# Hybrid encoder layer: a quarter of the output projection is computed inside the attention steps

### What does this kernel compute?

```python
h = rms_norm(x, mix_norm_g[l])
proj = h @ w_in[l]
aq, ak, av, hq, hf, hi, hg = jnp.split(proj, PROJ_SPLITS, axis=-1)
...
attn_out = chunked_band_attention(aq, ak, av, attn_rel_bias[l])   # softmax over 9 chunks of 64
...
ro = hgrn2_chunkwise(rq, rk, rv, jnp.log(f).reshape(shp))
ro = rms_norm(ro, hgrn_out_norm_g[l]) * jax.nn.silu(hg.astype(jnp.float32).reshape(shp))
hgrn_out = ro.reshape(B, S, HGRN_WIDTH).astype(x.dtype)
x = x + jnp.concatenate([attn_out, hgrn_out], axis=-1) @ w_out[l]
```

### What was edited?

For each of the eight row tiles, the part of the first column half that comes from the recurrent output (k tiles 4 to 7, 12 products) moves from the output projection into attention. A fill has two steps: in its first, four transposes of the recurrent output into PSUM bank 7, which ScalarE and VectorE split into high and low parts; in its second, six products ahead of the first transpose of probabilities and six ahead of the second. VectorE then adds the sum to x. Fills begin at steps 6, 8, ..., 20. The second column half still takes the recurrent output's transposes of the output stage, so those stay.

Bank 7 now belongs to the fills, so the transposes of q, k and the reciprocals go to bank 6, which the values also use, with waits for it. GpSimd takes two jobs from VectorE: the scaling of q and k by their norms (for pairs 1 to 3) and the normalising of the attention output (for pairs 0 to 2). The weights of the output projection are loaded and split in another order, and two of the splits stand at the end of attention.

```diff
-NORM_AT = ((6, 8), (5, 7))
...
+OUT_PIECES = ((2, 0), (3, 0), (2, 1), (3, 1), (0, 0), (1, 0), (0, 1), (1, 1))
+
+
+FILL_STEP = tuple(6 + 2 * t for t in range(TT))
+FILL_PARTS = {(1, 0): (0, 1), (1, 1): (2, 3)}
+SHARED, FILL_BANK = 6, 7
+
+
+def weight_slot(m):
+
+    return slot(P_OUT + (m - P_OUT) % 2) if m >= P_OUT + 4 else slot(m)
...
+            def out_pieces(first):
+                for i in range(first, first + 4):
+                    q, h = OUT_PIECES[i]
+                    piece(P_OUT + i, 0, wo[q][:, :, h * HALF:(h + 1) * HALF], 2)
...
             load_v(0)
+            sp.wait_ge(ro_stored, 16 * HH)
+            for g in range(2):
+                rows = slice(4 * (1 - g), 4 * (1 - g) + 4)
+                sp.dma_start(cath[:, rows, :], ro_d.rearrange("(t p) c -> p t c", p=P)[:, rows, :])\
+                  .then_inc(cat_loaded[g], 16)
             load_v(1)
-            out_pieces(1)
+            out_pieces(4)
...
+                pe.wait_ge(qkT_ready, 4 + in_shared["halves"])
+                if in_shared["rcps"]:
+                    pe.wait_ge(rcp_ready, 2 * in_shared["rcps"])
                 for q, (t, n, c0) in enumerate(parts):
-                    b = 6 * HALF + q * P
+                    b = SHARED * HALF + q * P
...
+            def turn_half(p, n, w, place):
 
                 if p >= 2 and n == 0:
                     pe.wait_ge(rcp_ready, 2 * (p - 2) + 2)
+                pe.wait_ge(outT_ready, 2 * (w - 3 + place) + 2)
+                in_shared["halves"] += 1
                 pe.wait_ge(qk_normed, 2 * p + n // 2 + 1)
                 pe.wait_ge(qkT_ready, 4 * p + n)
                 for t in range(4):
-                    mm = pe.transpose(ps[:, 7 * HALF + t * P:7 * HALF + (t + 1) * P],
+                    mm = pe.transpose(ps[:, SHARED * HALF + t * P:SHARED * HALF + (t + 1) * P],
...
+            def turn_fill(t):
+
+                if t in (0, 4):
+                    pe.wait_ge(cat_loaded[t // 4], 16)
+                if t:
+                    pe.wait_ge(fill_added, t)
+                b = FILL_BANK * HALF
+                for k in range(4):
+                    mm = pe.transpose(ps[:, b + k * P:b + (k + 1) * P],
+                                      cath[:, CAT_ORDER[t], k * P:(k + 1) * P], ident[:, :])
+                mm.then_inc(fill_turned, 1)
+
+            def fill(w, place):
+
+                for t, first in enumerate(FILL_STEP):
+                    if (w, place) == (first, 0):
+                        turn_fill(t)
+                    for k in FILL_PARTS.get((w - first, place), ()):
+                        if k == 0:
+                            pe.wait_ge(fill_ready, t + 1)
+                            if t == 0:
+                                pe.wait_ge(split_lo, P_OUT + 2)
+                        s, c0 = slot(P_OUT + k // 2), (k % 2) * HALF
+                        a = [fhi[:, t % 2, k * P:(k + 1) * P], (flo0, flo1)[t % 2][:, k * P:(k + 1) * P]]
+                        b = [v[:, s, c0:c0 + HALF] for v in (whi, wlo)]
+                        mm = three(bank(FILL_BANK), a, b, k == 0, k == 3)
+                        if k == 3:
+                            mm.then_inc(fill_done, 1)
...
                 if w == STEPS:
                     turn_cat(0)
                     turn_cat(1)
+                halves(w, 0)
+                fill(w, 0)
                 if 1 <= w <= STEPS:
                     turn(2 * w - 2)
-                halves(w, 0)
                 if w == STEPS + 1:
                     turn_cat(2)
                 if w >= 2:
                     values(w - 2)
+                fill(w, 1)
                 if 1 <= w <= STEPS:
                     turn(2 * w - 1)
                 halves(w, 1)
...
+            for t in range(TT):
+                pe.wait_ge(hT_ready if t else hT_hi_ready, TT * R_CAT + t + 1)
+                if t == 2:
+                    pe.wait_ge(outT_ready, NV)
+                if t == 3:
+                    pe.wait_ge(rcp_ready, 2 * PAIRS + 2)
+                if t >= 4:
+                    pe.wait_ge(x_added, t - 3)
+                dst = bank(4 + t % 4)
+                if t == 0:
+                    pe.wait_ge(split_lo, P_OUT + 6)
+                    ab = [out_operands(CAT_ORDER[0], 0, k) for k in range(4)]
+                    mm = late_tokens(dst, [a for a, _ in ab], [b for _, b in ab], 0,
+                                     lambda: pe.wait_ge(hT_ready, TT * R_CAT + 1))
+                else:
+                    for k in range(4):
+                        mm = three(dst, *out_operands(CAT_ORDER[t], 0, k), k == 0, k == 3)
+                        if t == TT - 1 and k == 1:
                             mm.then_inc(piece_used, 1)
-                    if ab:
-                        mm = late_tokens(bank(4), [a for a, _ in ab], [b for _, b in ab], 0,
-                                         lambda: pe.wait_ge(hT_ready, TT * R_CAT + 1))
-                    mm.then_inc(row_done, 1)
-                    if h == 0 and t + 4 < TT:
-                        turn_cat(t + 4)
-                    if h == 1 and t >= 1:
-                        turn_tile(R_FFN2, t - 1)
+                mm.then_inc(row_done, 1)
+                if t + 4 < TT:
+                    turn_cat(t + 4)
+            for t in range(TT):
+                pe.wait_ge(x_added, 8 + t - 3)
+                order = (4, 5, 6, 7, 0, 1, 2, 3) if t < TT - 1 else range(KT)
+                for n, k in enumerate(order):
+                    if t == 0 and k in (0, 2):
+                        pe.wait_ge(split_lo, P_OUT + 6 + k // 2 + 1)
+                    mm = three(bank(4 + t % 4), *out_operands(t, 1, k), n == 0, n == KT - 1)
+                    if t == TT - 1 and k in (1, 3, 5):
...
+            def fill_hi(t):
+
+                act.wait_ge(fill_turned, t + 1)
+                if t == 0:
+                    for s in range(2):
+                        act.wait_ge(proj_stored[s], 64 * 7)
+                if t >= 2:
+                    act.wait_ge(fill_done, t - 1)
+                act.activation(fhi[:, t % 2, :], bank(FILL_BANK), ACT.Copy).then_inc(fill_hi_ready, 1)
+
             take_qk(1, 2)
             for v in range(NV + 4):
+                if v < NV - NU:
+                    for n in (1, 3):
+                        if TURN_QK_AT[n][2] == v % NU:
+                            take_half(v // NU + 1, n)
                 if 2 <= v < NV + 2 and by_scalar(v - 2):
                     take_turned(v - 2)
+                if v // 2 in FILL_STEP and v % 2 == 0:
+                    fill_hi(FILL_STEP.index(v // 2))
...
+                if v in (NV - 2, NV - 1):
+                    act.wait_ge(fill_done, TT)
+                    split(P_OUT + 4 + v - (NV - 2))
...
+            def fill_lo(t):
+
+                dve.wait_ge(fill_hi_ready, t + 1)
+                dve.tensor_tensor((flo0, flo1)[t % 2][:, :], bank(FILL_BANK), fhi[:, t % 2, :].bitcast(F32),
+                                  ALU.subtract).then_inc(fill_ready, 1)
+
+            def fill_add(t):
+
+                dve.wait_ge(fill_done, t + 1)
+                dst = xs[:, CAT_ORDER[t], 0:HALF]
+                dve.tensor_tensor(dst, bank(FILL_BANK), dst, ALU.add).then_inc(fill_added, 1)
...
-                early = v == NORM_AT[0][0]
-                if early:
-                    copy_turned(v - 2)
-                    norm_qk(v // NU + 1, 0)
                 if v == NV - 2:
                     keep_rcp(PAIRS - 1, 0)
                 if v < NV:
                     maxima(v)
                 if v == 1:
                     read_out(HH - 1)
-                if 2 <= v < NV + 2 and not by_scalar(v - 2) and not early:
+                if NU <= v < NV and v % NU == 4:
+                    keep_rcp(v // NU - 1)
+                if v % 2 and v // 2 - 1 in FILL_STEP:
+                    fill_add(FILL_STEP.index(v // 2 - 1))
+                if v % 2 == 0 and v // 2 in FILL_STEP:
+                    fill_lo(FILL_STEP.index(v // 2))
+                if 2 <= v < NV + 2 and not by_scalar(v - 2):
                     copy_turned(v - 2)
+                if v in (NV, NV + 1):
+                    split(P_OUT + 4 + v - NV)
                 if v < NV - NU:
...
-                    if v % NU == 4:
-                        keep_rcp(p)
-                    if v % NU in (10, 11):
-                        norm_out(p, v % NU - 10)
...
+                    if p:
+                        pool.wait_ge(qk_rstd, n + 1)
+                        v = (qin, kin)[w].rearrange("p t (h d) -> p (t h) d", d=DH)
+                        r = rsq[:, w, :].unsqueeze(2).to_broadcast([P, 16, DH])
+                        pool.tensor_tensor(v, v, r, ALU.mult).then_inc(qk_normed, 1)
...
+            def norm_out(p):
+
+                pool.wait_ge(row_loaded, 32 * (p + 1))
+                pool.wait_ge(outT_ready, NU * (p + 1))
+                for g in range(2):
+                    cols = slice(HALF * (1 - g), HALF * (1 - g) + HALF)
```

(164 more changed lines are left out.)

21 lines of the change are left out of this document (9 added, 12 removed).

### Where does the old version spend its time?

One profiled execution on the slowest core, in us unless ns is written; L12 is line 12 of the kernel. 1 busy time (PEld: TensorE's weight loads), 2 busy tenths in 40 slices (PEclk: granted clock), 3 DMA queues, 4 the chain that ended last, 5 costly groups with the idle time before them and its releaser, 6 DMA issues. The chain is left out here.

```text
span 1875.7 us, 24370 instructions
## 1 busy us (share of the span) xinstructions
PE 1861.4 (99%) x9112; PEld 1539.6 (82%) x9112; DVE 1126.4 (60%) x1601; ACT 674.7 (36%) x1037; POOL 405.5 (22%) x319
## 2 busy tenths in 40 slices
PE   9999999999999999999999999999999999999999
PEld 8888888888888888888888677888888888888887
DVE  6966666665556631157667874477666666655564
ACT  7432333323333533211223773363232332333332
POOL 2043422242103110002211410001334223411030
PEclk9999999999999999999999999999999999999999
DMA  5355445446866433334332630233554544368663
GB/s 183 112 197 188 149 154 178 143 149 229 326 198 195 135 118 119 132 127 135 137 126 87 203 83 13 73 107 113 197 195 141 177 155 164 129 251 304 219 195 135
DMA packets 225724, 298.63 MB, mean 159 GB/s; under 512 B 15601, under 2 KB 122297, under 8 KB 225618
## 3 DMA queue, kind: packets, MB, share of 16 engines
q1 hardware_dynamic: 211136, 264.32, 41.5%
q0 software_dynamic: 6272, 18.14, 2.9%
q10 hardware_dynamic: 8210, 14.75, 2.0%
HBM read 208.23 MB, written 92.59 MB: 160 GB/s over the span
## 5 line engine op out<-in xcount | busy, mean ns | idle before, releaser
L744 PE MATMUL ps<-hThi,whi 128*128 128x512 f32 x888 | 347.1, 391 | 0.2 <-DVE hid L1776 0.2
L745 PE MATMUL ps<-hTlo,whi 128*128 128x512 f32 x888 | 346.1, 390 | 0.0
L746 PE MATMUL ps<-hThi,wlo 128*128 128x512 f32 x888 | 346.1, 390 | 0.0
L744 PE MATMUL ps<-whi 128*128 128x512 f32 x616 | 240.4, 390 | 0.0
L745 PE MATMUL ps<-wlo,whi 128*128 128x512 f32 x616 | 240.1, 390 | 0.0
L746 PE MATMUL ps<-whi,wlo 128*128 128x512 f32 x616 | 240.0, 390 | 0.0
L744 PEld LDWEIGHTS ps<-hThi,whi 128*128 128x128 f32 x888 | 166.8, 188 | 34.9 <-issue 0.9
L746 PEld LDWEIGHTS ps<-hThi,wlo 128*128 128x128 f32 x888 | 166.8, 188 | 34.7
L745 PEld LDWEIGHTS ps<-hTlo,whi 128*128 128x128 f32 x888 | 166.8, 188 | 33.9
L744 PE MATMUL ps<-hXhi,whi 128*128 128x512 f32 x480 | 187.2, 390 | 0.9 <-issue 0.9
L1748 DVE TENSOR_TENSOR wlo<-raw,whi 128x512 fp32r<-128x512 f32 x176 | 128.8, 736 | 98.1 <-ACT whi L1298 98.1
(11 more groups left out here) (223 smaller groups left out, 2816.5 us busy)
## 6 DMA issues: line engine op xcount, KB each, us to landing
hid_scratch<-hid SPq DMA_DIRECT2D x132, 256.0 KB, 3.3
raw<-ffn_w_gate SPq DMA_DIRECT2D x44, 512.0 KB, 3.8
raw<-ffn_w_up SPq DMA_DIRECT2D x44, 512.0 KB, 4.9
wdb<-ffn_w_down SPq DMA_DIRECT2D x44, 512.0 KB, 4.1
wd_scratch<-wdb SPq DMA_DIRECT2D x88, 256.0 KB, 4.4
raw<-hid_scratch SPq DMA_DIRECT2D x80, 256.0 KB, 2.7
rawx<-hid_scratch SPq DMA_DIRECT2D x74, 256.0 KB, 2.8
raw<-w_in SPq DMA_DIRECT2D x28, 512.0 KB, 5.1
```

The source lines that it names most:

```text
L744: pe.matmul(dst, ahi, bhi, start=first, stop=False, skip_group_check=onto)
L745: pe.matmul(dst, ahi, blo, start=False, stop=False, skip_group_check=onto)
L746: return pe.matmul(dst, alo, bhi, start=False, stop=last, skip_group_check=onto)
```

### How fast was the old version?

| | before |
|---|---|
| time, median of 3 runs | 1878.41 us (1877.81 to 1878.97) |
| span of the profiled execution | 1875.7 us |
| granted TensorE clock, mean | 1.000 |
| PE busy, whole span | 1861.4 us (99%) |
| DVE busy | 1126.4 us (60%) |
| ACT busy | 674.7 us (36%) |
| POOL busy | 405.5 us (22%) |

### Did it help?

The edit hardly moved the run time (+0.43%).

| | time, median | ratio to before, 95% interval |
|---|---|---|
| before, beside it on the chip | 1877.86 us (1877.55 to 1878.97) | |
| changed | 1886.24 us (1885.66 to 1886.33) | 1.0043 [1.0031, 1.0054] |

The change makes the kernel slower by 8.4 us. The two profiled executions differ by 8.8 us (1875.7 and 1884.5). In both, TensorE's granted clock is 1.000.

What follows compares the result with a forecast made beforehand. TensorE was taken to bound attention and the output stage. Transposes 3.5, stalls 8, less 2.5 idle, plus 1 made +10 us, cut to +8 for absorbed stall: 1886 us, range 1880 to 1892.

Steps and rivals of the forecast that it cites:

- The products cost the same in either place, net nothing.: 96 moved products, about 0.23 us each: 22 us taken from the output stage and 22 us given to attention.
- The doubled transposes cost 3.5 us.: Fills need their own transposes of the recurrent output, eight groups of 0.43 us; the output stage keeps its own: +3.5 us.
- VectorE has no slack in a step; a fill puts ScalarE's copy and the low part ahead of the unit's copy and the maxima.: In a fill's first step VectorE waits for ScalarE's copy, makes the low part (about 0.7 us), then copies and makes maxima.
- 0.8 us in five fills, 1.4 us in three: 8 us.: Stall in fills: 0.8 us in five where VectorE copies the unit, 1.4 us in three where ScalarE first does: +8 us.
- a lump of 1 us: Shared bank 6, extra splits at attention's end and a shorter first output tile together add perhaps 1 us.
- 2.5 us of idle time go, the rest adds 1 us, and the long second steps absorb 2 us.: TensorE's idle time may give 2.5 us, smaller costs add 1 us; stall absorbed in second steps lowers +10 to +8.
- The 2.6 us that were counted: TensorE's idle time in attention from step 6 on, busy 75.4 of 78.0 us: all that can be filled.
- The 2 us of absorbed stall: Long second steps absorb some stall, so the sum of +10 us was forecast as +8.
- Off the path: The jobs given to GpSimd were said to be off the path; no time was counted for them.

### Why was the prediction right, with the stall too large and the wait for the shared bank left in a lump?

The forecast was 1886 us, slower; the measured time is 1886.24 us. The direction and the mechanism were right, and the exact hit owes something to errors that cancel. Measured by the steps the sum is 3.4 us for the doubled transposes, 5.6 us of new waits and 1.1 us of slower products, less 1.9 us of idle time used: 8.2 us.

**The main cause.** TensorE bounds attention, so moving products into it saves nothing, and the fills add two things there. One is a second set of transposes: put alone into the kernel before they cost 3.2 us. The other is 5.6 us of new waits in the fill's steps, from VectorE's order of work: with the low part of the fill's operand made behind the maxima 4.5 us of the time go (4.1 us by the steps), and with the reciprocals copied ahead of the maxima as well another 1.6 us (1.5 us by the steps). In steps 8 and 14 both orders hold the step, one nearly as long as the other, so the two figures are for these edits in this order. With both, the kernel is at 1880.16 us, 2.2 us over before. Against the new waits stand 1.9 us of old idle time that the fills did use: steps 6 to 21 with both orders changed take 92.9 us, less 22.9 for the products (2.86 us in each of eight fills) and 3.4 for the transposes is 66.5, against 68.4 before.

**"The products cost the same in either place, net nothing."** Nearly. A fill's twelve products take 2.86 us in attention (step 19 takes 6.78 us after and 3.92 us before), and a row tile became 2.72 us shorter in the output stage: 0.14 us a fill, 1.1 us in all, that the prediction didn't have. A stream of these large products starts slowly behind work of another kind. Here in a fill, behind the scores, then in the output stage, behind four transposes:

```profile
1062.99 0.50 PE L772 MATMUL ps<-whi,fhi 128*128 128x512 f32 x1
1063.33 0.40 PE L773 MATMUL ps<-wlo,fhi 128*128 128x512 f32 x1
1063.56 0.40 PE L774 MATMUL ps<-whi,flo 128*128 128x512 f32 x1
...
1174.85 0.49 PE L772 MATMUL ps<-whi,hThi 128*128 128x512 f32 x1
1175.17 0.39 PE L773 MATMUL ps<-wlo,hThi 128*128 128x512 f32 x1
1175.40 0.39 PE L774 MATMUL ps<-whi,hTlo 128*128 128x512 f32 x1
```

In the fill the second starts 0.34 us behind the first, the third 0.23 us behind the second; in the output stage it is 0.32 and 0.23 us. A row tile of the output stage with transposes ahead of it keeps its one slow start, and a fill has two more. With all twelve in one place the second steps were about 0.05 us shorter, so the split into two places is a small part of it; that the starts make up the rest is inferred from these rows and was not tested apart.

**"The doubled transposes cost 3.5 us."** Right: 0.43 or 0.44 us a fill, 3.2 us measured alone in the kernel before. In the changed kernel they don't come back in full when they are left out: with the late low part 28 of 32 fewer gave 0.6 us, and with the reciprocals first as well 1.4 us, where 3.0 us would be their whole length. In the other steps a wait for bank 6 takes their place.

**"VectorE has no slack in a step; a fill puts ScalarE's copy and the low part ahead of the unit's copy and the maxima."** Right, and this was the step that gave the direction. The waits stand in the trace where they were put, and go when the low part is made later. On the order the Trainium skill, "TensorE: Matmul & The Clock Gate", in the table at its head, lists the queues of ScalarE, VectorE and GpSimd as strictly first in, first out; this trace agrees, since a copy whose input was ready at about 1059.3 us began at 1060.08 us, behind the low part that stood ahead of it.

**"0.8 us in five fills, 1.4 us in three: 8 us."** This is the term that was mis-sized: the new waits came to 5.6 us and not 8. In the five fills where VectorE copies the unit, the late low part gave back 0.49 to 0.56 us each. In the three where ScalarE takes it first (steps 8, 14 and 20), the stall was about 0.8 us and not 1.4. All three show the named chain, ScalarE's copy of the fill, the low part, the maxima, the scores. In step 20 the late low part gave back 0.80 us. In steps 8 and 14 it gave back only 0.17 us, since a second wait stood close behind the first: TensorE waits 0.65 us with the values for bank 6, which reciprocals and values share after the change. Another 0.71 us came back when VectorE copied the reciprocals first. The last 0.4 us stood in steps 11 and 17, 0.2 us each, and went with the late low part. The prediction had this bank only in a lump of 1 us. The Trainium skill, "PSUM — Partial Sum Buffer", section "PSUM bank collisions raise a hardware error", has bank and quadrant, not the address, as what semaphores must guard; the changed kernel does so, and the price of a shared bank appears here as these waits of 0.65 us. No run here let two engines meet in one bank.

**"2.5 us of idle time go, the rest adds 1 us, and the long second steps absorb 2 us."** Of the idle time 1.9 us went. The 2.6 us that were counted reach to the end of attention; 1.0 us of them is a wait for the last pair's reciprocals behind step 21, which no fill reaches and which is unchanged after. The waits in steps 6 to 21 came to 1.5 us. The 1 us was meant for the shared bank, the end of attention and the first output tile; the last two cost nothing (the last step before the output stage takes 5.22 us against 5.21, and the wait ahead of the first output product is 0.57 us in both), and the 1.1 us of slower product starts, which it didn't name, is of its size. The 2 us of absorbed stall were taken off without a row behind them, and happened to bring the too large stall down to what it was.

**GpSimd.** "Off the path" holds. Its normalising takes longer than VectorE's did (1.28 us against 0.68 us for 128x512), but no wait of TensorE in steps 6 to 21 names it.

What stays open: the 0.8 us by which the profiled execution was late before attention began. Five later runs with the same code ahead of attention began it at 1030.3 to 1030.4 us, like the kernel before (1030.43), so it is taken for scatter. Whether copying the reciprocals first would gain anything while the low part is early was not run; the trace of step 8 says no. And the late low part gained 4.5 us by the medians but 4.1 us by the steps; the 0.4 us between them has no cause shown.

### What carries over to other kernels?

Before moving work into a stage to fill it, look at which engine the stage's own steps wait for, and at how much slack its queue has: here TensorE was idle for 2.6 of 78 us, 1.5 of them in the steps that were filled, and the helper operations of the fill in VectorE's queue cost more than that. Place a helper operation behind the ones that the next main instruction needs, and not where its input happens to be ready: one line of order was worth 4.5 us. Count what must be done twice at full price, and when a buffer is freed by letting two jobs share another, look for the short copy that the second job now waits for.

### What did the runs show of the hardware that was not expected?

- The first 128x512 product behind the scores, the values or four transposes holds TensorE for 0.32 to 0.34 us, a following one for 0.23 us. A fill of twelve costs 2.86 us in attention against 2.72 us in the output stage, but putting its two halves together gained only about 0.05 us.
- Two waits of nearly the same length can stand in one step: removing one gave 0.17 us, removing both 0.88 us (5.29, 5.12 and 4.41 us).
- Leaving out 28 transposes of a bound engine saved 0.6 us in one kernel, 1.4 us in another, and adding 32 cost 3.2 us in a third. Work on the busiest engine can stand in the shadow of a wait: its removal is worth only what the wait behind it leaves over.
